# Row projections of a hybrid decoder step: the 64-row token tile's product with W_in issued as two half-width products into two halves of a PSUM bank's partitions

## The reference, cut to what the change touches

The step serves one prompt of 512 tokens and eight samples of 8 tokens each (64 rows), all in float32. The change acts in the input projection of the layer: every token row is normalised, modulated and multiplied with `w_in` (1024 x 3368), and the product is cut into queries, key and value rows, gate logits and the inputs of the delta-rule mixer.

## Time and profile before

| what | before |
|---|---|
| median of 3 runs | 1207.08 us (1201.68 to 1209.57) |
| the profiled execution's own time | 1205.98 us |
| its span in the profile | 1204.4 us |
| mean granted clock of TensorE | 0.895 of full speed |
| busy share: PE, PEld, DVE, ACT, POOL | 85%, 57%, 37%, 24%, 22% |

### The profile page before, as it was taken

The page is one execution under the profiler, slowest core; times in us unless marked ns, Lnnn a source line. Parts: engine busy times, 40 slices in busy tenths (PEclk is TensorE's granted clock), DMA queues, the critical chain, the costliest instruction groups (busy, mean ns, idle before and its releaser), DMA issues. The chain is left out here.

```text
span 1204.4 us, 21890 instructions
## 1 busy us (share of the span) xinstructions
PE 1023.8 (85%) x8707; PEld 680.7 (57%) x8707; DVE 451.4 (37%) x876; ACT 293.0 (24%) x649; POOL 264.7 (22%) x386
## 2 busy tenths in 40 slices
PE   3899999997999688898779997889399878788756
PEld 1546776775657578887645664445355544445432
DVE  2300000026561255567447874145522223222316
ACT  4100000005550210011246752111023223222222
POOL 6000000321002154302034641200023333233310
PEclk9899999998998799898857997999589988888887
DMA  9975316137200200000164414581849999999945
GB/s 339 358 286 209 140 70 140 48 95 243 104 6 1 42 2 4 3 3 2 22 163 101 109 51 163 167 310 53 343 170 394 394 386 369 356 365 385 380 135 197
DMA packets 86874, 214.09 MB, mean 178 GB/s; under 512 B 31477, under 2 KB 54701, under 8 KB 71086
## 3 DMA queue, kind: packets, MB, share of 16 engines
q1 hardware_dynamic: 73874, 188.93, 44.6%
q0 software_dynamic: 10144, 20.47, 5.5%
q10 hardware_dynamic: 2756, 3.27, 0.8%
HBM read 254.83 MB, written 29.75 MB: 236 GB/s over the span
## 5 line engine op out<-in xcount | busy, mean ns | idle before, releaser
L2140 POOL DMA_INDIRECT ys_dram<-late,ids x49 | 45.3, 924 | 183.8 <-ACT late L2338 176.1
L510 PE MATMUL PS<-hT,wring 128*128 128x288 f32 x256 | 83.6, 409 | 0.0
L511 PE MATMUL PS<-hT,wring 128*128 128x288 f32 x256 | 83.0, 406 | 0.0
L2510 DVE COPY mixT<-PS 128x128 f32<-128x128 f32 x49 | 14.3, 292 | 175.4 <-PE PS L2249 175.4
L2230 PE MATMUL PS<-ring,mixT 128*64 128x256 f32 x304 | 72.0, 392 | 4.3 <-DMA ring<-in_expert_w_down_dram 2.4
L2231 PE MATMUL PS<-ring,mixT 128*64 128x256 f32 x304 | 72.1, 393 | 0.0
L2134 POOL DMA_INDIRECT mixT<-h_dram,ids x49 | 46.5, 950 | 115.0 <-DVE ids L2477 92.6
L2230 PEld LDWEIGHTS PS<-ring,mixT 128*64 128x64 f32 x304 | 42.9, 143 | 33.6 <-issue 13.5
L2164 PE MATMUL PS<-late,mixT 128*128 128x512 f32 x128 | 57.2, 608 | 1.4 <-PEq L2558 1.4
L510 PEld LDWEIGHTS PS<-hT,wring 128*128 128x128 f32 x256 | 48.3, 190 | 16.7 <-issue 2.1
L552 POOL DMA_DIRECT2D late<-in_cache_cmp_k_dram x32 | 17.2, 537 | 180.5 <-issue 180.5
(11 more groups left out here) (523 smaller groups left out, 2295.4 us busy)
## 6 DMA issues: line engine op xcount, KB each, us to landing
ring<-in_expert_w_gate_dram SPq DMA_DIRECT2D x25, 1024.0 KB
ring<-in_expert_w_up_dram SPq DMA_DIRECT2D x25, 1024.0 KB
ring<-in_expert_w_down_dram SPq DMA_DIRECT2D x25, 1024.0 KB
late<-in_w_ada_dram SPq DMA_DIRECT2D x8, 2048.0 KB
late<-in_expert_w_gate_dram SPq DMA_DIRECT2D x8, 1024.0 KB
late<-in_expert_w_up_dram SPq DMA_DIRECT2D x8, 1024.0 KB
late<-in_expert_w_down_dram SPq DMA_DIRECT2D x8, 1024.0 KB
mod_r<-in_expert_w_gate_dram SPq DMA_DIRECT2D x8, 1024.0 KB
```

The source lines that it names most:

```text
L510: MM(PS[:, b, 0:HALF], lhs, hT[:, k, 0:HALF], **s)
L511: last = MM(PS[:, b + 1, 0:HALF], lhs, hT[:, k, HALF:NTOK], **s)
L2140: pool.indirect_dma_start(m.ys_dram.ap(), bass.IndirectOffsetOnAxis(ap=ids[:, 1, j:j + 1], axis=0), yr[:, n % 2, :], None, bounds_check=LA ...
```

```diff
@@ evacuate
             else:
                 r = ROWS[i]
                 o = (0, ZA // 2, ZA)[g]
+                dst = m.z[0:r, i, o:o + w]
+                if i == PT:
+                    copy(dst[:, 0:w // 2], PS[0:r, b, 0:w // 2])
+                    copy(dst[:, w // 2:], PS[r:2 * r, b, 0:w // 2]).then_inc(done, 1)
+                    return
                 src = PS[0:r, b, 0:w] if w <= 512 else PS[0:r, b:b + 2, 0:w // 2]
-                dst = m.z[0:r, i, o:o + w]
                 if w > 512:
                     dst = dst.rearrange("p (b n) -> p b n", b=2)
                 copy(dst, src).then_inc(done, 1)
@@ block.tensor
                         r = ROWS[i]
                         lhs = hT[:, k, i * P:i * P + r]
-                        if w <= 512:
+                        if i == PT:
+                            MM(PS[0:r, b, 0:w // 2], lhs, wring[:, g % 3, k, 0:w // 2], **s)
+                            last = MM(PS[r:2 * r, b, 0:w // 2], lhs, wring[:, g % 3, k, w // 2:w], **s)
+                        elif w <= 512:
                             last = MM(PS[0:r, b, 0:w], lhs, wring[:, g % 3, k, 0:w], **s)
                         else:
                             MM(PS[0:r, b, 0:w // 2], lhs, wring[:, g % 3, k, 0:w // 2], **s)
```

## The result

| what | before | after |
|---|---|---|
| median | 1207.08 us (1201.68 to 1210.58, 7 runs) | 1197.32 us (1194.04 to 1198.19, 7 runs) |
| ratio to before | | 0.9924, 95% interval 0.9903 to 0.9944 |
| profiled execution, its span | 1205.98 us, 1204.4 us | 1197.44 us, 1195.9 us |
| mean granted clock of TensorE | 0.895 | 0.901 |

What follows compares the result with a forecast made beforehand. TensorE was taken to bound the kernel where the change acts. The half-filled tile's 7.1 + 2 x 5.4 = 17.9 us should halve, saving 9: 1207 - 9 = 1198 us, range 1191 to 1205.

Steps and rivals of the forecast that it cites:

- TensorE alone bounds it here: Front-stage stretches around the change: TensorE always busy at full clock, VectorE and ScalarE about 1 us in 20, transfers 58 to 66%.
- 7.1 and twice 5.4 us: Half-filled tile before the change: 7.1 us in the 528-column group, 5.4 in each 396-column group, 17.9 together; half, 9, saved.
- A pair of passes of 264 columns: Half-filled tile, 528-column group: two halves run at once, costing one pass, 0.22 us.
- pairs of 256 columns in the expert stage: Expert stage, same form: its two products start 0.01 us apart, the next pair 0.22 us later, so halves run at once.
- The way in which the prediction saw the kernel end slower: Half-filled tile: halves in series, some 32 extra stationary loads exposed at up to 0.2 us each; about 1213 us.
- the added copies: One more copy in each of the three half-filled-tile units, hidden by two other bank pairs and many microseconds.
- the earlier loads: Later front-stage loads wait for TensorE's counts and move forward; transfers have room for 3 us earlier per unit.
- nearly the whole 9 us: Behind the front stage all starts follow its barrier, so nearly all 9 us saved there reach the kernel's end.

## Why the prediction was right

**The main cause.** The tile of 64 tokens fills half of TensorE's 128 columns. Its product is now cut into two of half the width, which stand next to each other in the program and use the two halves of the columns; both run at once. By this the row products (the projections of all token rows in three groups of weight columns, with the first 32 passes left out) take 8.82 us less: 88.21 us in both traces of the kernel before, and 79.39, 79.39 and 79.38 us in three traces of the kernel after. The kernel went from 1207.08 to 1197.32 us, 9.8 us. TensorE has no idle moment in this part of the front stage, so what it saves there reaches the end.

**What bounds the kernel.** The prediction said that TensorE alone bounds it here. After the change TensorE is still busy in all of the 15 us up to the end of the row products, at a granted clock of 1.00. With the half-filled tile's products run three times over, the row products became 17.84 us longer and the kernel took 1211.92 us, 14.6, 19.2 and 14.1 us above the three medians of the changed kernel, of which the second was taken on the same chip. Added time comes through, too, within the scatter of the medians.

**The sum.** The prediction took 7.1 and twice 5.4 us for the half-filled tile in the three groups, halved the 17.9, and had 9 us. Measured were 8.82 us. A pair of passes of 264 columns was to cost as much as one, 0.22 us, after pairs of 256 columns in the expert stage; the pairs now start 0.22 us apart, and those of 198 columns 0.17.

**That the halves run at once, and that this is the cause.** With the same halves and the same copies, but all products of one half ahead of the other's, most passes came singly, the row products took 86.23 us, 6.84 of the 8.82 us were lost again, and the kernel took 1200.56 us. With two narrow products that alternate but write the same partitions, nothing was saved: 88.31 us, and a ratio of 0.9979 (0.9955 to 1.0004). So it takes both, the other half of the columns and the alternation. The Trainium skill's page "TensorEngine Tiling (Array Packing)", section "Theoretical Speedup", gives up to twofold where one dimension is at most 64, here the columns of the stationary operand. This trace agrees, with one pair of 264-column passes in the 0.22 us of one pass.

**The loads of the stationary operand.** The way in which the prediction saw the kernel end slower had the halves in series and each of some 32 extra loads exposed at 0.2 us or less, 6 us in all. The run with two narrow products in the same half had those 32 loads and the products in series in the two 396-column groups, and its row products lost 0.1 us. The loads hide behind the passes even then; that price was too high.

**The copies and the transfers.** The prediction let the added copies and the earlier loads hide. The two copies of a tile take 0.32 to 0.38 us each, and TensorE waits for none of them; transfers take 74% of the stretch from 70 to 90 us after the change and still come in time.

**What reaches the end.** The prediction expected nearly the whole 9 us, and did not say how far the stages behind the front move by themselves. They take 927.5 and 927.2 us in two traces of the kernel before, and 926.3, 925.8 and 929.2 us in three of the kernel after: no gain and no loss that can be put down to the change. But the changed kernel's three medians, 1197.32, 1192.69 and 1197.86 us, lie 9.8, 13.6 and 8.4 us below the runs of the kernel before that were made beside them, where the row products account for 8.8. That the first came within 1 us of the predicted 1198 is partly luck.

**What stays open.** Two medians were lower than the row products account for: with the halves in series the kernel ended 3.1 to 8.1 us below the runs of the kernel before beside it, with 2.0 us in the row products, and the changed kernel's second timing was 10.1 to 20.3 us below, with 8.8. The unedited kernel timed against itself gave 1.0008 (0.9983 to 1.0034), but on another chip than these two, so it does not rule out an effect of the timing there. Nor can their traces decide it: the traced execution with the halves in series took 1204.75 us where the median is 1200.56, that of the second timing 1195.15 where it is 1192.69. The stages behind the front, which no edit touches, took from 921.9 to 929.2 us in the eight traces, so single executions move by as much. What moved these medians was not found.

## What to carry to other kernels

Where a stationary operand has 64 columns and TensorE is the bound, send two streams to the two halves of the output partitions in neighbouring products; the work then costs about half (3.71 us instead of 7.27 in the widest group here), and the gain is its time in the trace, halved, if TensorE has no idle time up to the next barrier. Alternate the halves product by product: with one half after the other, only some three of 16 passes overlapped, and 6.84 of the 8.82 us were lost. A gain of 9 us in 1200 is best read from the length of the phase itself, which repeated to 0.01 us, and not from the medians, which moved by several us.

## What the runs showed of the hardware that was not expected

By the start times in the traces, TensorE starts passes out of the program's order where they lie in different halves of the columns. With all products of the first half ahead of the second's, the first pass of the second half began at 68.19 us, ahead of the last three passes of the first half, which began at 68.35, 68.52 and 68.68, and the row products were 2.0 us shorter than those of the kernel before. The Trainium skill's page "TensorE: Matmul & The Clock Gate", section "The mechanism" of Part 3, has matmuls start in strict program order; in this trace they did not, and the measurement decides.

One stage can lose what the next gains, in the same program: from one execution of the kernel before to another the delta-rule stage went from 200.4 to 203.5 us and attention from 157.0 to 153.8, with granted clocks of 0.87 and 0.86, and of 0.83 and 0.90.
